# The first and third feed-forward blocks of a two-layer trunk by seven products in place of eight

**Profile.** How to read it: one execution, slowest core, us unless ns; L and a number is a source line. 1 busy time by engine, 2 the same in 40 slices (tenths; PEclk the granted TensorE clock), 3 DMA queues, 4 the chain that set the end, 5 groups by cost and what they waited for, 6 DMA issues and landing times.

```text
span 2664.5 us, 43372 instructions
## 1 busy us (share of the span) xinstructions
PE 2530.1 (95%) x18515; PEld 2397.0 (90%) x18515; DVE 1465.9 (55%) x1847; ACT 908.6 (34%) x1219; POOL 100.4 (4%) x205
## 2 busy tenths in 40 slices
PE   7999999999998799999998999999997969999998
PEld 6999999999766599999998999999995649999998
DVE  7433345584354338787785344334543834877867
ACT  5222123443122325343343322222324743433422
POOL 1000000000011200000000100000011020000000
PEclk9999999999889889999999899999997989999999
DMA  5222322222122212322222322332241042223232
GB/s 176 84 81 76 95 73 69 67 67 93 43 76 63 75 53 59 108 91 79 88 80 80 117 79 71 87 94 68 76 142 67 10 157 75 81 75 104 70 105 68
DMA packets 313445, 221.36 MB, mean 83 GB/s; under 512 B 13257, under 2 KB 305377, under 8 KB 313300
## 3 DMA queue, kind: packets, MB, share of 16 engines
q1 hardware_dynamic: 304148, 185.84, 23.8%
q0 software_dynamic: 9152, 33.43, 3.8%
HBM read 206.78 MB, written 12.45 MB: 82 GB/s over the span
## 4 chain that ended last, share of the span: by engine, by line
PE 76%; DVE 16%; issue 3%; DMA 3%; ACT 2%; SPq 0%; POOLq 0%; POOL 0%; DVEq 0%; ACTq 0%
PE psum L637 42%; PE psum L1439 10%; PE psum L663 6%; PE psum L1379 4%; DVE wlo L1210 3%; DMA raw<-in_w_ffn_up 2%; PE psum L2749 1%; PE psum L2033 1%; PE psum L2092 1%; PE psum L2084 1%; PE psum L2347 1%; DVE raw L1227 1%; DVE raw L1229 1%; DVE mixed L1532 1%; DVE hs_lo L1536 1%
## 5 line engine op out<-in xcount | busy, mean ns | idle before, releaser
L637 PE MATMUL psum<-act_hi,whi 128*128 128x288 f32 (+1 forms) x2096 | 452.6, 298 | 7.0 <-DVE act_lo L3063 2.3
L637 PE MATMUL psum<-act_hi,wlo 128*128 128x288 f32 (+1 forms) x2096 | 450.6, 297 | 0.0
L637 PE MATMUL psum<-act_lo,whi 128*128 128x288 f32 (+1 forms) x2096 | 450.0, 296 | 0.0
L616 DVE TENSOR_TENSOR wlo<-raw,whi 128x2048 fp32r<-128x2048 f32 x114 | 261.2, 2291 | 172.2 <-ACT whi L609 172.1
L637 PEld LDWEIGHTS psum<-act_hi,whi 128*128 128x128 f32 (+1 forms) x2096 | 335.4, 186 | 9.6 <-DVE act_lo L3063 2.7
L637 PEld LDWEIGHTS psum<-act_lo,whi 128*128 128x128 f32 (+1 forms) x2096 | 335.6, 186 | 0.3
L637 PEld LDWEIGHTS psum<-act_hi,wlo 128*128 128x128 f32 (+1 forms) x2096 | 335.2, 186 | 0.4
L1205 ACT ACTIVATE whi<-raw 128x1024 fp32r<-128x1024 f32 (+2 forms) x212 | 204.5, 974 | 363.3 <-PE psum L1439 171.5
L1210 DVE TENSOR_TENSOR wlo<-raw,whi 128x1024 fp32r<-128x1024 f32 (+2 forms) x212 | 237.0, 1119 | 70.8 <-ACT whi L1205 70.7
L609 ACT ACTIVATE whi<-raw 128x2048 fp32r<-128x2048 f32 x114 | 217.2, 1905 | 120.7 <-PE psum L637 118.3
L1379 PE MATMUL psum<-bx_hi,whi 128*128 128x288 f32 x640 | 191.1, 299 | 4.0 <-DVE wlo L1210 2.8
(11 more groups left out here) (467 smaller groups left out, 4875.4 us busy)
## 6 DMA issues: line engine op xcount, KB each, us to landing
raw<-in_w_ffn_up SPq DMA_DIRECT2D x88, 512.0 KB, 5.0
raw<-in_w_ffn_up SPq DMA_DIRECT2D x176, 256.0 KB, 3.5
raw<-in_w_ffn_down SPq DMA_DIRECT2D x80, 384.0 KB, 3.7
raw<-in_w_ffn_down SPq DMA_DIRECT2D x32, 320.0 KB, 3.6
raw<-in_w_out SPq DMA_DIRECT2D x16, 512.0 KB, 4.4
raw<-in_w_in_a SPq DMA_DIRECT2D x14, 512.0 KB, 4.6
raw<-in_w_in_a SPq DMA_DIRECT2D x16, 384.0 KB, 3.9
raw<-in_w_kv SPq DMA_DIRECT2D x12, 512.0 KB, 4.2
```

The lines of the kernel that those rows point to most:

```text
L616: dve.tensor_tensor(wlo[j][:, :], raw[j][:, :], whi[j][:, :].bitcast(F32), ALU.subtract) \
L637: last = pe.matmul(psum[0:width, 4 * j + 2 * m + h, 0:HALF], w[:, k, cols], a[:, k, h * HALF:(h + 1) * HALF], start=(k == 0 and step == 0) ...
```

**Old kernel.**

| | us |
|---|---|
| median of 3 runs | 2660.25 (2658.9 to 2661.9) |
| the profiled execution, its time | 2666.12 |
| its span | 2664.5 |
| TensorE busy | 2530.1 (95%) |
| VectorE busy | 1465.9 (55%) |
| ScalarE busy | 908.6 (34%) |
| mean granted TensorE clock | 0.963 |

**Computes.**

```python
D_MODEL = 1024
D_FF = ((8 * D_MODEL // 3 + 127) // 128) * 128      # 2816

def swiglu(h, w_up, w_down):
    g, u = jnp.split(h @ w_up, 2, axis=-1)
    return (jax.nn.silu(g) * u) @ w_down

def run_trunk(x, ...):
    for l in range(DEPTH):
        if l == N_A_LAYERS:
            k_new, v_new = shared_kv(x, g_kv, w_kv, g_k_b)
            ...
        x = x + 0.5 * swiglu(rms_norm(x, g_ffn1[l]), w_ffn1_up[l], w_ffn1_down[l])
        h = rms_norm(x, g_mix[l])
        ...                                          # mixer A or B
        x = x + mix @ w_out[l]
        x = x + 0.5 * swiglu(rms_norm(x, g_ffn2[l]), w_ffn2_up[l], w_ffn2_down[l])
```

**Patch.** Blocks one and three use the `seven_*` functions too, and the `ffn_*` functions are gone. `sevens` now has four members. What the second and fourth block get from the output projection ahead of them (the first weight units, the token chunks in high and low part, the scaled tokens) has to come from elsewhere in the other two:

- The token chunks in high and low part are made in the place where they were made before (`mem_act`, `kv_act` and their VectorE twins), now with the counters of `seven`.
- The scaled tokens `xg0` and `xg1` are all made at the start of the block, eight copies on ScalarE behind a wait for the stores of the keys (block one) or of keys and values (block three), since they lie where set-up inputs, or keys and values, lay.
- In block three the factors t2 to t4 lie in a three-slot buffer of their own (`bk_hi`, `bk_lo`), and t1 takes the place of the token chunks `act[:, 0:4, last_half]`, which the first pair reads; so its high part waits until the first pair is done, and it is made after t2.
- `t2` is summed into `xg1` rather than over t1, in all blocks.
- The norm columns of these two blocks are finished before the block, so the steps for them are left out of it.
- The input projections that follow (`ina`, `inb`) wait for the last update of the token sums.

```diff
-SEVEN_FFN = (1, 3)
+        beside_keys = ExitStack()
+        sb("below_bk", [P, 16 * TOK], scope=beside_keys)
+        bk_hi = sb("bk_hi", [P, 3, QD, HALF], F32R, scope=beside_keys)
+        bk_lo = sb("bk_lo", [P, 3, QD, HALF], F32R, scope=beside_keys)
...
-        sevens = [Seven(s) for s in range(len(SEVEN_FFN))]
+        sevens = [Seven(q) for q in range(4)]
...
-                    "t1": extra[:, 0, :, :], "t2": extra[:, 1, :, :], "t3": extra[:, 2, :, :], "t4": extra[:, 3, :, :]}
+                    "t1": whole[:, 0:QD, last_half] if extra.shape[1] == 3 else extra[:, 3, :, :],
+                    "t2": extra[:, 0, :, :], "t3": extra[:, 1, :, :], "t4": extra[:, 2, :, :]}
...
-            if n == 2:
-                dve.wait_ge(S.b_lo, W.factor("t1"))
-            if n > 2:
-                dve.wait_ge(S.t_ready, W.t(2))
+            if n > 1:
+                dve.wait_ge(S.t_ready, W.t(min(n - 1, 2)))
...
         def seven_act(act, q, W, own, g, gains, norm=None):
...
                     if pair == 0:
+                        if norm is None:
+                            unit_hi(act, W, 2)
+                            act.wait_ge(*((S.keys_stored, 32), (S.kv_stored, 64))[q // 2])
+                            if q == 2:
+                                act.wait_ge(S.kt_turned, 6)
+                            for k in range(KD):
+                                x_gained(act, own, k)
                         ahead(0)
-                        factor_hi(act, W, "t1")
-                        norm_act(act, norm)
+                        if q != 2:
+                            factor_hi(act, W, "t1")
+                        if norm is not None:
+                            norm_act(act, norm)
                         ahead(1)
                         factor_hi(act, W, "t2")
                         silu(ups, 0)
                         ahead(2)
                         h_high(ups, 0, 0)
                         ahead(3)
+                        if q == 2:
+                            act.wait_ge(S.part_done, W.done(4))
+                            factor_hi(act, W, "t1")
                         silu(ups, 1)
...
         def ina_pe(pe, nth, norm):
+            pe.wait_ge(S.down_done, sevens[0].down(16))
...
-            ffn_pe(pe, 0, 0)
-            ina_pe(pe, 1, 1)
+            seven_pe(pe, 0, sevens[0])
+            ina_pe(pe, 0, 1)
...
-            ffn_pe(pe, 2, 3)
-            inb_pe(pe, 4, 4)
+            seven_pe(pe, 2, sevens[2])
+            inb_pe(pe, 2, 4)
```

More of the change, by code:

```diff
@@ L36 @@
 FF = 2816
-FF_PARTS = (12, 10)
 M = 256
@@ L47 @@
 SLOT = 2048
-FFN_TILES = sum(n + KD for n in FF_PARTS)
 SEVEN_PARTS = (6, 6, 6, 4)
-SEVEN_FFN = (1, 3)
 QD = KD // 2
@@ L55 @@
 BASE_FFN = [4]
-BASE_INA = BASE_FFN[0] + FFN_TILES
+BASE_INA = BASE_FFN[0]
 INA_TILES = 16
@@ L61 @@
 BASE_FFN.append(BASE_KV + 6)
-BASE_INB = BASE_FFN[2] + FFN_TILES
+BASE_INB = BASE_FFN[2]
 BASE_OUTB = BASE_INB + 4
@@ L318, in factor, with chunk @@
     def factor(self, name):
-        return 2 + 12 * self.s + self.FACTOR[name]
+        return 2 + 12 * self.s + {"t1": 10 if self.s == 2 else 9, "t2": 9 if self.s == 2 else 10, "t3": 11, "t4": 12}[name]
+    def chunk(self, k):
+        return 2 + 12 * self.s + k + 1
     def t(self, n):
@@ L457, in build @@
         setup.close()
[L460 to L465, removed]
         seven = ExitStack()
@@ L951, in mem_act @@
             norm_act(act, 0)
-            split_hi(act, 4, 0)
+            unit_hi(act, sevens[0], 0)
+            unit_hi(act, sevens[0], 1)
             for k in range(KD):
-                gained_hi(act, k, gain("ffn1", 0))
+                chunk_hi(act, gain("ffn1", 0), k)
         def mem_dve(dve, c):
@@ L986, in mem_dve @@
             norm_dve(dve, 0)
-            split_lo(dve, 4, 0)
+            unit_lo(dve, sevens[0], 0)
+            unit_lo(dve, sevens[0], 1)
             for k in range(KD):
-                gained_lo(dve, k, gain("ffn1", 0), 0)
+                chunk_lo(dve, sevens[0], gain("ffn1", 0), k)
             values(1)
@@ L1007, in ffn_weights @@
                 ((I["w_ffn1_up"], I["w_ffn1_down"]), (I["w_ffn2_up"], I["w_ffn2_down"]))[q % 2][1][l]
[L1009 to L1062, removed]
-                            norm_act(act, norm)
[L1064 to L1109, removed]
-                        dve.wait_ge(S.hh_ready, 2 * i + (ups + j + 1))
-                        dve.tensor_tensor(h_lo[:, 2 * i + j, :], h_raw[j][:, :], h_hi[:, 2 * i + j, :].bitcast(F32),
-                                          ALU.subtract).then_inc(S.hl_ready, 1)
[L1113 to L1116, removed]
-                if part and g is not None:
-                    sum_squares_start(dve, g)
-                def down(i):
-                    for j in range(2):
-                        n = n_down + 2 * i + j
-                        split_lo(dve, n + 1, 1 - j)
-                        dve.wait_ge(S.tile_done, n + 1)
-                        x = halves(x_t[:, 2 * i + j, :]) if isinstance(i, int) else \
-                            x_t[:, 2 * i + j, :].rearrange("p (h n) -> p h n", h=2)
-                        dve.scalar_tensor_tensor(x, region(j)[:, 0:2, 0:HALF], 0.5, x, ALU.mult, ALU.add) \
-                            .then_inc(region_free[j], 1)
-                        if part and g is not None:
-                            gained_lo(dve, 2 * i + j, gains, nth)
-                            sum_square(dve, j, g, 2 * i + j)
-                if part and g is not None:
-                    for i in range(KD // 2):
-                        down(i)
-                elif n_down + KD == N_TILES:
-                    with dve.Fori(0, KD // 2 - 1) as i:
-                        down(i)
-                    down(KD // 2 - 1)
-                else:
-                    with dve.Fori(0, KD // 2) as i:
-                        down(i)
@@ L1162, in factors @@
                     "b21": whole[:, QD:KD, first_half], "b22": whole[:, QD:KD, last_half],
-                    "t1": extra[:, 0, :, :], "t2": extra[:, 1, :, :], "t3": extra[:, 2, :, :], "t4": extra[:, 3, :, :]}
-        factors_hi, factors_lo = factors(act_hi, bx_hi), factors(act_lo, bx_lo)
-        factors_raw = {"b11": xg0[:, :, first_half], "t1": xg0[:, :, last_half], "t2": xg0[:, :, last_half],
+                    "t1": whole[:, 0:QD, last_half] if extra.shape[1] == 3 else extra[:, 3, :, :],
+                    "t2": extra[:, 0, :, :], "t3": extra[:, 1, :, :], "t4": extra[:, 2, :, :]}
+        factors_hi, factors_lo = ([factors(w, (x, x, y, x)[q]) for q in range(4)]
+                                  for w, x, y in ((act_hi, bx_hi, bk_hi), (act_lo, bx_lo, bk_lo)))
+        factors_raw = {"b11": xg0[:, :, first_half], "t1": xg0[:, :, last_half], "t2": xg1[:, :, last_half],
                        "t3": xg0[:, :, first_half], "b21": xg1[:, :, first_half], "t4": xg1[:, :, first_half],
@@ L1242, in factor_sum, with x_gained, chunk_hi, chunk_lo @@
             dve.wait_ge(S.xg_ready, W.xg(QD if n == 1 else KD))
[L1243 to L1246 removed]
+            if n > 1:
+                dve.wait_ge(S.t_ready, W.t(min(n - 1, 2)))
             a, b = (("t1", "b11"), ("b22", "t1"), ("t2", "b11"), ("b21", "t2"))[n - 1]
             dve.tensor_tensor(factors_raw[name], factors_raw[a], factors_raw[b], ALU.subtract).then_inc(S.t_ready, 1)
[L1250 to L1256 removed]
+        def x_gained(act, gains, k):
+            act.activation((xg0, xg1)[k // QD][:, k % QD, :], x_t[:, k, :], ACT.Copy, scale=gains[:, k:k + 1]) \
+                .then_inc(S.xg_ready, 1)
+        def chunk_hi(act, gains, k):
+            act.activation(act_hi[:, k, :], x_t[:, k, :], ACT.Copy, scale=gains[:, k:k + 1]).then_inc(S.b_hi, 1)
+        def chunk_lo(dve, W, gains, k):
+            dve.wait_ge(S.b_hi, W.chunk(k))
+            dve.scalar_tensor_tensor(act_lo[:, k, :], x_t[:, k, :], gains[:, k:k + 1], act_hi[:, k, :].bitcast(F32),
+                                     ALU.mult, ALU.subtract).then_inc(S.b_lo, 1)
+        def out_act(act, base, g, gains, W):
             for t in range(4):
@@ L1262, in out_act @@
                 else:
-                    unit_hi(act, W, 0, base)
-                    unit_hi(act, W, 1, base)
+                    unit_hi(act, W, 0)
+                    unit_hi(act, W, 1)
                     act.wait_ge(S.tile_done, n + 1)
-                    chunk_hi(0)
-                    chunk_hi(1)
+                    chunk_hi(act, gains, 0)
+                    chunk_hi(act, gains, 1)
                 act.wait_ge(region_free[j], n // 2 + 1)
@@ L1271, in out_act @@
                     if t == 3:
-                        chunk_hi(2 + m)
+                        chunk_hi(act, gains, 2 + m)
                     else:
-                        x_gained(2 * t + m)
+                        x_gained(act, gains, 2 * t + m)
             for k in range(4, KD):
-                chunk_hi(k)
-            unit_hi(act, W, 2, base)
+                chunk_hi(act, gains, k)
+            unit_hi(act, W, 2)
```

(146 more changed lines are left out.)

39 lines of the change are left out of this document (17 added, 22 removed).

**Estimate beforehand.** TensorE was taken to bound blocks one and three: each saves 32 us, gives back about 15 and keeps 17, so 2660.25 - 2 x 17 = 2626 us, with a range of 2614 to 2640 us.

**Outcome.** The kernel now needs 1.1% less time.

The changed kernel takes 2633.49 us (median of 5 runs, 2627.33 to 2640.27) against 2660.47 us before (5 runs). The ratio is 0.9893 with a 95% interval of [0.9868, 0.9917], which is 22 to 35 us less. The profiled executions have spans of 2664.5 and 2633.7 us, 30.8 us apart.

A forecast was written before the change was run, and what follows sets the result against it.

The forecast's parts named there:

- Main cause: Feed-forward of blocks one and three: 240 fewer TensorE products in each, at 0.133 us, saving 32 us a block.
- The path: Blocks one and three: TensorE sets the time without a gap, so all 32 us a block lie on the path.
- What is given back: Blocks one and three: gaps read from block two, 18 us, less a 2.6 us gap; about 15 given back, 17 kept.
- the credit of 2.6 us a block: End of block one: TensorE already had a 2.6 us gap, from 483.89 to 486.46, set against the new gaps.
- The waits inside a block: Gaps read from block two: 3.5 us at the start, none in the first part, 5 us for two other parts together.
- VectorE has room: VectorE, read from block two, is busy for only 87.22 us in 108, so it has room.
- The end wait: Block's end, read from block two: 9.5 us of gaps, with TensorE waiting 8.0 us for the last token-sum update.
- Block three: First factor's high part waits for the first pair; a 3.2 us product set hides most of 2.6 us; 1 us allowed.
- The strongest objection: Both starts: TensorE starves, falls to half clock, loses over 20 us more a block than block two; about 2670 us; slower 0.02.

**Why the prediction was right, and where its terms were off.**

The forecast was 2626 us, 34 us less than before; the time is 2633.49 us, 27 us less. It was faster, as forecast, and within the range of 2614 to 2640 us.

**Main cause.** The blocks are limited by TensorE, and the form by seven takes 240 matmuls of 0.133 us from each of two blocks. When these 480 were put back with all else left as changed, the kernel took 2685.18 us, 51.7 us more than the changed kernel and 0.84% more than the one before. So the products taken out are the whole of the gain. A little over half of their 64 us is lost again to what comes with the form: VectorE's sums inside the blocks, and the wait for VectorE with the slow clock behind it at their ends.

**The path.** The forecast said that TensorE alone sets the time in the two blocks and that all products removed count. The trace agrees: in block one TensorE was busy for all of 425 us before.

**What is given back, in block one.** Its own products lasted from 61.5 to 483.7 us before and from 61.0 to 459.4 after, 23.8 us less and not 32: 8.2 us went into waits and slow clock inside the block. Then TensorE stood idle for 8.0 us, and the first 48 products of the projection took 7.87 us in place of 6.25 (483.71 to 489.96 before). 23.8 - 8.0 - 1.6 leaves 14.2 us, and 0.5 us of earlier start makes the 14.65 us by which the norm sums (eight small products behind the projection's first tile) come earlier. The forecast had 15 us given back and 17 kept.

**The step that failed** is the credit of 2.6 us a block for a gap that block one was said to have already, at its end. That gap, between two TensorE pieces of the chain of waits, held 21 products of the next stage, off the chain, one each 0.12 us. The window view of block one before had TensorE busy for 425.00 of 425.00 us, which contradicts a gap. Since the projection now waits for the last update of all the token sums, this overlap is gone and the wait of 8.0 us is all new. Without the credit the sum gives 28 us for both blocks, and 27 with the 1 us allowed for block three, which was named but not put into the sum; the traces show 30.6, the medians 27.0.

**The waits inside a block** were sized rightly from the block that worked this way already: 8.5 forecast, 8.2 measured in block one. The sentence that VectorE has room was too simple. VectorE was busy for 319 of 406 us, and with its four weight sums a pair cut to one column the 2928 products of block one took 389.7 in place of 398.6 us, which is their 0.133 us each and nothing more. So in block one all that was lost inside came with these sums: 4.7 us of TensorE's waits for VectorE, about 1.7 us of half clock behind the longest of them (an estimate: half of the 3.4 us at that level), and gaps too short for the rows. In the other blocks the same cut gave 5.8 to 7.0 us. An average with room hides stretches in which TensorE waits for VectorE.

**The end wait** was seen, but its cause was not worked out. It is VectorE's queue: chunks and squares of the update before (2.1 us behind the last product), 0.7 us for ScalarE, 2.3 us for the next weights' low part, 2.8 us for the last update. With the sums cut it stayed at 8.0 us. With the projection's wait loosened, with ScalarE's split put earlier as well, or with the update ahead of the split, the idle time in one piece fell to 5.2, 6.2 and 7.1 us. But the norm sums behind block one came 16.0, 15.4 and 15.1 us after its last product, against 15.7: all three leave VectorE's work as it is, and products that started sooner ran at half clock (at a mean granted clock of 0.57 for 10.4 us with the wait loosened). Over the three hand-overs behind blocks one, two and three each order gave 2 to 3 us. That taking work out of this stretch would give more was not tried.

**Block three.** The forecast allowed 1 us for the first factor, whose high part waits for the end of the first pair. The chain of waits there has 1.2 us for that high part, and then VectorE's and ScalarE's work until the next product on the chain at 1533.41; TensorE waited 1.7 us there in all, about as in block one (2.1 us). The block kept 15.9 us against 14.2 in block one, each from its first product to the norm sums behind it, so this place cost nothing that can be seen.

**The strongest objection**, that TensorE starves at the starts, falls to half clock and loses over 20 us more a block than block two did, happened only in small: the start of block one has 2.1 us of idle time and then 3.4 us at half clock, and all its losses inside are 8.2 us.

**What stays open.** Both stretches together account for 30.6 us, but the medians are 27.0 us apart, within the interval of 22 to 35. The mixers, which the change leaves alone, differ by several us between executions: the stretch from the norm sums behind block one to those at block two's start took 522.3 us in the changed kernel and 529.4 us in the one with the last update put ahead of the weights' low part, with 3132 and 3131 matmuls. The change also gave the second factor another place in blocks two and four. From the norm sums at its start to those behind it block two took 2.5 us less than before, block four to the end of the kernel 1.0 us more; no run tells whether that place has a part in it. Orders of work worth 1 us a block can't be told from each other by their times in this kernel, only in the trace, and there from the stage's own first or last product: block one's first product came between 60.8 and 63.4 us in these executions.

**What to carry to other kernels.**

A gap between two pieces of an engine in the chain of waits isn't idle time: look at the engine's busy time or its timeline there before counting on it. Where work is taken from the engine that limits, count what the other engines get, at the hand-over to the next stage above all: at a busy share of 79% for VectorE, its sums still cost 6 to 9 us inside a block of 406, and its queue 8 us at the block's end. Here the wait at a hand-over was the length of a queue; loosening it or turning two entries of the queue round cut the idle time by 1 to 3 us, but little of that reached the next stage, which then ran longer at half clock. Before two executions are compared by when a stage ends, look at when it began.

**What the runs showed of the hardware.**

After the 8.0 us of idle time TensorE goes on at half clock for 4 us. The timeline after shows 128x256 products start 0.21 us apart and then, from about 471.7 us on, 0.12:

```profile
467.82 0.42 PE L660 MATMUL psum<-whi,act_lo 128*128 128x256 f32 x1
468.04 0.42 PE L660 MATMUL psum<-wlo,act_hi 128*128 128x256 f32 x1
...
473.11 0.28 PE L660 MATMUL psum<-whi,act_lo 128*128 128x256 f32 x1
473.23 0.28 PE L660 MATMUL psum<-wlo,act_hi 128*128 128x256 f32 x1
```

The granted clock was 0.5, the level of 1.2 GHz, from 467.4 to 471.4 us; it had fallen in the idle time before (0.61 from 461 to 463 us, 0.50 from there on). The Trainium skill, "TensorE: Matmul & The Clock Gate", section "Wait — 56ns, not 53.3ns?", gives a start-to-start distance of exactly N ÷ 1.2 GHz for a cold array, by which 213 ns is an estimate for 256 columns, and by that statement the trace agrees with its 0.21 us. For the full clock the same section of the Trainium skill has N ÷ 2.4 GHz and about 2.5 ns, by which 109 ns is an estimate for 256 columns and 122.5 ns for 288. Here these fp32r products stood 120 ns and 133 ns apart, so the two differ, and the measured distances hold for this kernel.

A shorter wait did not always bring the clock down. At the start of block one TensorE waited 2.1 us for VectorE in every kernel that had the sums in full. In the changed kernel the granted clock then was 0.51 for 3.5 us, and in the one with the last update put ahead of the weights' low part 0.52 for 3 us. In the three others (240 products a block put back, the wait loosened, ScalarE's split put earlier) it stayed at 1.00. Where the clock fell, the block's own 2928 products took 398.6 and 399.0 us, and with the wait loosened and with the split put earlier 397.0 and 397.1.
